# Two halves of TensorE's columns: parts of one sum, or two different results, in the last stage of a two-layer encoder

## The diff under test

In the token units the halves of the columns now hold different results. `att`, `conv`, `merge`: half t holds tile t, all eight k; 16 matmuls of 128 columns take the place of 8 of 256. `in` units go in pairs: pair p has inner tiles 2p and 2p+1, its first unit the k 0 to 3 of both, its second the k 4 to 7; half f holds gate and up of tile 2p+f. Nothing is left to add, so one transposition of 128x128 takes the place of two folds. In the last stage SiLU and gating come ahead of it, on token rows, for two tiles at once: ScalarE applies the norm's factor (`trms`, one per row) and SiLU, VectorE factor and product, TensorE transposes into `pov`, ScalarE copies to `hs`. POOL has no part in it any more. The sum for this norm is made per row, behind the second unit. `last` units put both halves into `ptr`; the end has two copies and four transpositions. The weights in DRAM are laid out for this. The diff, cut:

```diff
+            def rows_of(slot, src, n=1):
+                func(ev[:, slot:slot + n, :].rearrange("p s n -> p (s n)"), src, ACT.Copy).then_inc(rows_out, 1)
+            def silu_pair(p):
+                act.wait_ge(used, LAST0 + 2 * p + 2)
+                if p == 0:
+                    act.wait_ge(rms_ready, ROOT_OF["norm", 3 * DEPTH - 1] + 1)
+                if p >= 2:
+                    act.wait_ge(h_rows, p - 1)
+                func(sg[:, p % 2, 0:P], pair_sums(p, 0), ACT.Silu, scale=trms[:, 0:1]).then_inc(silu_rows, 1)
+            def take_pair(p):
+                act.wait_ge(h_turned, p + 1)
+                func(hs[:, 2 * p:2 * p + 2, :], turned_pair(p).rearrange("p (t n) -> p t n", t=2), ACT.Copy)\
+                    .then_inc(hs_there, 1)
...
-                    if 2 <= t <= KF + 1:
-                        silu(at, t - 2)
+                    if t % 2 == 0 and 2 <= t <= KF:
+                        take_pair(t // 2 - 1)
+                    if t % 2 and t < KF:
+                        silu_pair(t // 2)
                     if u + 1 == len(UNITS):
                         act.wait_ge(used, u + 1)
-                        act.wait_ge(folded, len(BY_TOKEN))
-                        for q in range(KD // 2):
-                            token_sums(q, (ptr, pov)[q // 2][:, q % 2 * 2 * P:(q % 2 + 1) * 2 * P])
+                        for q in range(0, KD // 2, 2):
+                            rows_of(q, ptr[:, q * P:(q + 2) * P], 2)
...
+            def turn_rows(slot, o):
                 pe.wait_ge(taken, o - BANKS + 1)
-                for t in range(2):
-                    ins = mm(po[:, o % BANKS, t * CHUNK:(t + 1) * CHUNK], ev[:, slot, t * P:(t + 1) * P], fold[:, :],
-                             start=True, stop=True)
-                ins.then_inc(folded, 1)
+                nc.tensor.transpose(po[:, o % BANKS, 0:P], ev[:, slot, :], ident[:, :]).then_inc(rows_turned, 1)
...
                 for k in range(KD):
                     if before:
                         before(k)
-                    wt = weights(u)[:, 2 * k:2 * k + 2, :].rearrange("p t n -> p (t n)")
-                    ins = by_token(pscore[:, n % 2, 0:2 * P], operand(k), k, wt, k < 2, k >= KD - 2)
+                    for t, r in enumerate(HALVES):
+                        ins = mm(pscore[r, n % 2, 0:P], operand(k), weights(u)[:, t * KD + k, :], start=k == 0,
+                                 stop=k == KD - 1, skip_group_check=True)
                 return ins
+            def pair_unit(u, w):
+                p, part = w.i // 2, w.i % 2
+                pe.wait_ge(w_in[SLOT_OF[u]], 16 * USE_OF[u])
+                if p >= 2:
+                    pe.wait_ge(h_rows, p - 1)
+                for k in range(part * KD // 2, (part + 1) * KD // 2):
+                    if p == 0:
+                        pe.wait_ge(x_ready, norm_of(w) * KD + k + 1)
+                    for f, r in enumerate(HALVES):
+                        b = k % (KD // 2) * 4 + f * 2
+                        wt = weights(u)[:, b:b + 2, :].rearrange("p b n -> p (b n)")
+                        ins = mm(pscore[r, p % 2, 0:2 * P], normed(norm_of(w), k, cols(MINE)), wt, start=k == 0,
+                                 stop=k == KD - 1, skip_group_check=True)
+                ins.then_inc(used, 1)
+                if w.i == 1:
+                    stat(("norm", norm_of(w)), width(STAGE_COLS[w.at]))
+                if part == 0 and p:
+                    turn_pair(p - 1)
+            def turn_pair(p):
+                if p == 0:
+                    pe.wait_ge(o_done, len(BATCHES[0]) + len(BATCHES[1]))
+                pe.wait_ge(h_rows, p + 1)
+                if p >= 2:
+                    pe.wait_ge(hs_there, p - 1)
+                nc.tensor.transpose(turned_pair(p), gu[:, p % 2, 0, 0:P], ident[:, :]).then_inc(h_turned, 1)
...
-                for half in range(2):
-                    for k in (2 * i, 2 * i + 1):
-                        pe.wait_ge(h_done, LAST * KF + k + 1)
-                        b = k % 2 * KD + half * KD // 2
+                pe.wait_ge(hs_there, w.i + 1)
+                for k in (2 * w.i, 2 * w.i + 1):
+                    for f, r in enumerate(HALVES):
+                        b = k % 2 * KD + f * KD // 2
                         wt = weights(u)[:, b:b + KD // 2, :].rearrange("p m n -> p (m n)")
-                        ins = by_token((ptr, pov)[half], inner_tile(LAST, k), k, wt, k < 2, k >= KF - 2)
+                        ins = mm(ptr[r, :], inner_tile(LAST, k), wt, start=k == 0, stop=k == KF - 1,
+                                 skip_group_check=True)
                 ins.then_inc(used, 1)
-                fold_unit(u - 1)
+                if w.i == 0:
+                    turn_pair(KF // 2 - 1)
                 if u + 1 == len(UNITS):
                     for q in range(KD // 2):
-                        fold_sums(len(BY_TOKEN) + q, q, GROUP_OF[u] + q)
+                        pe.wait_ge(rows_out, len(BY_TOKEN) + q // 2 + 1)
+                        turn_rows(q, GROUP_OF[u] + q)
...
+                if name == ("norm", 3 * DEPTH - 1):
+                    for r in HALVES:
+                        ins = mm(pstat[r, T_STAT:T_STAT + 1], acc[:, 0:w], ones[:, 0:1], start=True, stop=True)
+                    ins.then_inc(stat_ready, 1)
+                    return
...
+            def h_pair(p):
+                dve.wait_ge(silu_rows, p + 1)
+                if p >= 2:
+                    dve.wait_ge(h_turned, p - 1)
+                stt(gu[:, p % 2, 0, 0:P], pair_sums(p, 1), trms[:, 0:1], sg[:, p % 2, 0:P], ALU.mult, ALU.mult)\
+                    .then_inc(h_rows, 1)
...
+                    if kind == "in" and i % 2:
+                        h_pair(i // 2)
                     if u + 1 == len(UNITS):
                         for q in range(KD // 2):
-                            dve.wait_ge(folded, len(BY_TOKEN) + q + 1)
-                            r = resid[:, 2 * q:2 * q + 2, cols(MINE)]
+                            dve.wait_ge(rows_turned, len(BY_TOKEN) + q + 1)
+                            r = resid[:, q:KD:KD // 2, cols(MINE)]
```

More of the change, by code:

```diff
@@ L147 @@
 PLAIN_IN, PLAIN_OUT = (1, 2, 3), (1, 2, 3)
-BY_TOKEN = [u for u, w in enumerate(UNITS) if (w.kind, w.at) in (("in", LAST), ("att", DEPTH - 1))
-            or ((w.kind, w.at) in (("conv", DEPTH - 1), ("merge", DEPTH - 1)) and w.i < KD // 2 - 1)]
+BY_TOKEN = [u for u, w in enumerate(UNITS) if w.at == DEPTH - 1
+            and (w.kind == "att" or w.kind in ("conv", "merge") and w.i < KD // 2 - 1)]
 TOKEN_OF = {u: n for n, u in enumerate(BY_TOKEN)}
@@ L186 @@
     GROUP_OF[_u] = _n
-    _n += not (_w.kind == "last" or _w.kind == "out" and _w.part == 0)
+    _n += not (_w.kind == "last" or (_w.kind, _w.at) == ("in", LAST) or _w.kind == "out" and _w.part == 0)
 def list_banks():
@@ L260, in build @@
         tstd, trms = sb("tstd", [P, 2]), sb("trms", [P, 2])
-        kmask, fold = sb("kmask", [P, 2, KEYS]), sb("fold", [P, CHUNK])
+        kmask = sb("kmask", [P, 2, KEYS])
         gu, sg = sb("gu", [P, 2, 2, NT]), sb("sg", [P, 2, NT])
@@ L442, in all_keys, with pair_sums, turned_pair @@
             return key_cols(l, *KEY_COLS[l])
+        def pair_sums(p, part):
+            return pscore[:, p % 2, part * P:(part + 1) * P]
+        def turned_pair(p):
+            return pov[:, p % 2 * P:(p % 2 + 1) * P]
         def inner_tile(s, t):
@@ L556, in _ @@
                 kind, at, i = w.kind, w.at, w.i
[L557 to L560, removed]
+                if kind == "in" and at < LAST:
                     if at in PLAIN_IN:
@@ L897, in products, with turn_unit @@
                 return ins
[L899 to L907, removed]
[L908 to L914 removed]
+            def turn_rows(slot, o):
+                pe.wait_ge(taken, o - BANKS + 1)
+                nc.tensor.transpose(po[:, o % BANKS, 0:P], ev[:, slot, :], ident[:, :]).then_inc(rows_turned, 1)
+            def turn_unit(u):
                 if u in TOKEN_OF:
[L917 removed]
+                    pe.wait_ge(rows_out, TOKEN_OF[u] + 1)
+                    turn_rows(TOKEN_OF[u] % 2, GROUP_OF[u])
             def token_unit(u, operand, before):
@@ L1146, in _ @@
                     continue
-                if kind in ("in", "out") and u not in TOKEN_OF:
+                if kind == "in" and at == LAST:
+                    pair_unit(u, w)
+                    continue
+                if kind in ("in", "out"):
                     (wide_unit if u in SPLIT_OF else plain_unit)(u, w)
@@ L1245, in inverse @@
                     nc.vector.reciprocal(trms[0:NT - OWN, 1:2], tstd[0:NT - OWN, 1:2])
+                if name == ("norm", 3 * DEPTH - 1):
+                    nc.vector.reciprocal(trms[:, 0:1], tstd[:, 0:1]).then_inc(rms_ready, 1)
+                    dve.wait_ge(rms_ready, ROOT_OF[name] + 1)
+                    return
                 a = NORM_COLS[name[1]][0] if name[0] == "norm" else 0
@@ L1529, in laid_out @@
```

(6 more changed lines are left out.)

42 lines of the change are left out of this document (19 added, 23 removed).

## The computation

```python
x = x + 1/2 * swiglu(rms_norm(x), ffn1_w_in, ffn1_w_out)
h = rms_norm(x)
proj = h @ w_in                         # conv GLU | q | k | v | gate logits
y_a = conv_module(proj[conv]) @ conv_w_out
y_b = window_attention(q, k, v) @ attn_w_out
x = x + (sigmoid(g_A) * y_a + sigmoid(g_B) * y_b) @ w_out
x = x + 1/2 * swiglu(rms_norm(x), ffn2_w_in, ffn2_w_out)

def swiglu(h, w_in, w_out):
    gate, up = split(h @ w_in)
    return (silu(gate) * up) @ w_out
```

## The kernel as it stood

| | |
|---|---|
| time, median of 3 runs | 807.92 us (807.19 to 808.06) |
| the profiled execution | 809.45 us, span of its slowest core (6) 807.9 us |
| spans of the 8 cores | 799.7 to 807.9 us |
| TensorE busy, weight loads | 95%, 88% of the span |
| VectorE, ScalarE, POOL busy | 39%, 38%, 23% |
| read from HBM | 210.92 MB, 261 GB/s over the span |

### Profiler output for the unedited kernel

How to read it: one execution, slowest core, us unless ns; L and a number is a source line. 1 busy time by engine, 2 the same in 40 slices (tenths; PEclk the granted TensorE clock), 3 DMA queues, 4 the chain that set the end, 5 groups by cost and what they waited for, 6 DMA issues and landing times.

```text
span 807.9 us, 19499 instructions; the slowest of 8 cores (799.7 to 807.9 us)
## 1 busy us (share of the span) xinstructions
PE 770.6 (95%) x6824; PEld 708.1 (88%) x6824; DVE 314.1 (39%) x796; ACT 304.3 (38%) x780; POOL 186.5 (23%) x411
## 2 busy tenths in 40 slices
PE   4999999999999999999999999999999697799997
PEld 4999999999989889999999999999999667576653
DVE  3988877742764973221111111111112737321110
ACT  5665555423687875020000011000003769613210
POOL 3211111210576561011110001111001536301110
PEclk9999999999999999999999999999999999899999
DMA  8999446889656456899656999655999997999980
GB/s 245 343 342 328 164 147 193 286 262 330 213 190 210 158 190 231 273 316 342 237 182 212 328 342 345 226 194 184 292 344 344 346 318 248 307 327 347 344 294 14
DMA packets 33763, 212.81 MB, mean 263 GB/s; under 512 B 5250, under 2 KB 5508, under 8 KB 12420
## 3 DMA queue, kind: packets, MB, share of 16 engines
q1 hardware_dynamic: 33348, 211.20, 77.9%
q10 hardware_dynamic: 320, 0.36, 0.1%
HBM read 210.92 MB, written 0.26 MB: 261 GB/s over the span
## 4 chain that ended last, share of the span: by engine, by line
PE 87%; issue 4%; DVE 3%; ACT 3%; POOL 1%; DMA 1%; ACTq 0%; SPq 0%; DVEq 0%; POOLq 0%
PE po L895 35%; PE pscore L895 10%; PE pscore L902 7%; PE po L972 6%; PE ptr L895 5%; PE pscore L972 4%; PE po L974 3%; PE po L910 3%; PE pscore L974 2%; PE ptr L972 2%; PE po L1018 1%; PE ptr L902 1%; PE pov L902 1%; DMA wts<-in_full 1%; POOL acc L513 1%
## 5 line engine op out<-in xcount | busy, mean ns | idle before, releaser
L526 POOL TENSOR_TENSOR cv<-cv,tapped 128x174 f32<-128x174 f32 (+1 forms) x240 | 98.3, 448 | 93.2 <-ACT tapped L751 93.0
L895 PE MATMUL po<-xg,wts 128*128 128x144 f32 (+2 forms) x608 | 84.7, 300 | 0.1
L1209 DVE TENSOR_TENSOR wlo<-wts,whi 128x2048 fp32r<-128x2048 f32 (+1 forms) x37 | 74.1, 2004 | 23.9 <-ACT whi L596 23.6
L895 PEld LDWEIGHTS po<-xg,wts 128*128 128x128 f32 x608 | 82.3, 190 | 0.9 <-issue 0.2
L663 ACT ACTIVATE sg<-gu 128x144 f32<-128x144 f32 (+2 forms) x88 | 27.9, 319 | 145.5 <-DVE gu L1354 144.9
L751 ACT ACTIVATE tapped<-ub,prm 128x174 f32<-128x174 f32 (+1 forms) x240 | 78.7, 387 | 4.6 <-POOL cv L526 1.9
L596 ACT ACTIVATE whi<-wts 128x2048 fp32r<-128x2048 f32 (+1 forms) x37 | 62.5, 1688 | 23.9 <-PE po L974 11.4
L895 PE MATMUL po<-xc,wts 128*64 128x64 f32 (+2 forms) x1024 | 65.1, 247 | 6.3 <-issue 6.3
L895 PEld LDWEIGHTS po<-xc,wts 128*64 128x64 f32 (+1 forms) x1024 | 63.2, 154 | 7.7 <-issue 7.0
L1281 DVE SCALAR_TENSOR_TENSOR pstat<-ub,prm,pstat 128x174 f32<-128x174 f32 (+1 forms) x232 | 61.3, 340 | 0.1
L630 ACT ACTIVATE sq<-resid 128x144 f32<-128x144 f32 (+2 forms) x48 | 14.3, 323 | 124.2 <-DVE resid L1452 40.6
(11 more groups left out here) (262 smaller groups left out, 1464.7 us busy)
## 6 DMA issues: line engine op xcount, KB each, us to landing
wts<-in_full SPq DMA_DIRECT2D x112, 1024.0 KB, 11.5
slot_h<-in_full SPq DMA_DIRECT2D x30, 1024.0 KB, 12.2
wts<-in_halves_w SPq DMA_DIRECT2D x35, 704.0 KB, 4.2
slot_m<-in_full SPq DMA_DIRECT2D x18, 1024.0 KB, 10.7
slot_x<-in_full SPq DMA_DIRECT2D x6, 1024.0 KB, 13.8
slot_m<-in_halves_w SPq DMA_DIRECT2D x6, 704.0 KB, 4.9
slot_h<-in_halves_w SPq DMA_DIRECT2D x5, 704.0 KB, 4.1
slot_x<-in_halves_w SPq DMA_DIRECT2D x2, 704.0 KB, 4.0
```

Source lines behind the costliest of these rows:

```text
L526: tt(mb[l].cv[:, j, 0:w], mb[l].cv[:, j, 0:w], mb[l].tapped[:, n % TAPPED, 0:w], ALU.add).then_inc(tap_added, 1)
L895: ins = mm(dst[f, :], weights(u)[:, b, f], operand(k), start=begin and n == 0, stop=last and n == len(blocks) - 1, skip_group_check=True)
L1209: tt(wlo[:, s, 0:n, :], weights(u)[:, 0:n, :], whi[:, s, 0:n, :].bitcast(F32), ALU.subtract)\
```

## On the chip

The kernel now needs 1.4% less time.

The changed kernel takes 796.15 us (median of three executions, 795.43 to 796.71); the kernel before took 807.63 in the same session (median of four, 807.19 to 808.06). The ratio is 0.9858, 95% interval [0.9844, 0.9873], or some 11.5 us less. Predicted was 795.7, 12.2 less. Executions in which the cores of one half of the chip show a lower granted clock over their whole length are left out of all times and ratios here, such as a fourth of 903.48 us (with it the median is 796.43), and where the profiled execution is one, what is said of it comes from the other cores.

A forecast was written before the change was run, and what follows sets the result against it. TensorE was taken to set the end, with weight transfers close behind. In units -11.9, entry -1.4 and +2.5, token units -0.7, end -0.7 sum to -12.2 us, from 807.92 to 795.7; range 792.5 to 801.5.

The forecast's parts named there:

- In units: Last stage: 22 fold groups of 0.74 us go, 11 transpositions of 0.40 (0.11 record, 0.29 passage) come; -11.9 us.
- Entry: Start of the last stage: earlier norm sum gives -1.4 us, TensorE idle at the first transposition costs +2.5.
- Token units: Ten att, conv, merge units: -0.30 us each, -3.0 together, reduced by late instructions to -0.7.
- The supply term: Token units: doubled instructions arrive late behind weight DMAs, demand equals supply; 2.3 us of cost.
- End: After the last matmuls: two copies and four transpositions replace four copies and eight folds, additions finish earlier; -0.7 us.
- the 0 for the output DMAs: End of the kernel: output DMAs move as many bytes in the same pieces, so no change in time.
- Supply is no limit: Rival: token units gain the full 3.0 us, total -14.5, weights become the limit; 793.4 us, chance 0.16.
- the 793: Floor in us from the last weights' landing, which the last unit would just meet if instruction supply were no limit.
- Supply is the limit: Rival: three to four instruction packets late by 1.5 us, clock halved after one; token part +3.3, 799.7 us, chance 0.17.
- the passage is the whole price: Rival: a fold group or transposition costs 0.74 us whatever is in it; 7.1 us less gain, 802.8 us, chance 0.08.
- the halves no longer overlap: Rival: in the 43 token units column halves stop overlapping, a unit takes 3.44 us; 870 us, chance 0.04.

The follow-up runs named there:

- runs 7 and 8: Changed kernel plus a second, unused transposition per pair, behind the first (7) or alone behind the pair's other unit (8); pair period 3.98 and 4.27 us, without it 3.86.
- run 6: Changed kernel, but from the middle of stage 2's in units on, units in ten of 18 slots transfer 1 of 16 weight blocks; 786.64 us, one execution.
- late_and_early_2: Changed kernel with turns one unit later and the root's table loaded ahead of the norm's sum, measured again on another chip; 794.59, 795.25, 796.24 us, ratio 0.9854.
- runs 1 to 3: Changed kernel with turns one unit later (796.77 to 799.54 us), root's table loaded ahead of the sum (796.56 to 798.03), or both (796.25 to 799.59).
- run 4: Changed kernel with turns one unit later, root's table loaded early, and last units transferring 8 of 16 weight blocks; 790.36, 790.42, 791.71 us, ratio 0.9798.
- run 3: Changed kernel with turns one unit later and the root's table loaded ahead of the norm's sum; 796.25 to 799.59 us.

## Review

### Why the prediction held, and where it did not

Core 6 before against core 4 after, the slowest of each, step by step. Of the 14.1 us between their spans, 3.5 lie ahead of the first att unit, in unchanged code, and are no part of this.

- *In units.* Predicted -11.9. Measured as what is left of the in and last units (75.03 to 66.02, -9.01) without the three entry items below: -9.01 + 1.53 - 2.53 - 1.69 = -11.70. Right; the pair is 3.86 for 3.84, and runs 7 and 8 measure its two parts. That ScalarE and VectorE hide under the next unit is right too: no turn after the first waits.
- *Entry.* The gain from an earlier sum: the second unit began 3.40 after the first; now the third begins 725.09 - 721.50 = 3.59 after it, so 3.40 + 1.72 - 3.59 = 1.53 for the predicted 1.4. The idle is 2.53 for 2.5. **The step failed in what follows it**: the idle was priced at its own length, and on six of eight cores the clock fell to half behind it, another 1.69 (5.29 - 3.60). The prediction looked at the clock only behind an idle of supply.
- *Token units.* Priced at -0.30 each. From the third att unit to the first in unit the core before takes 24.66 (701.49 to 726.15), now 721.50 - 698.37 = 23.13, of which 0.81 is idle: the eight units gave 24.66 - 23.13 + 0.81 = 2.34, or 0.29 each. The first two gave nothing on core 4 (698.37 - 692.33 = 6.04, for 5.63): they run at half clock behind an idle of 2.80 in the last gate unit, as they did before the change behind 4.17. **The supply term was mis-sized**: 2.3 predicted, 0.81 of idle here, and the part fell by 1.75 in the mean of the cores where 0.7 was predicted. The mechanism is the right one as far as run 6 goes; demand equal to supply was read as one late packet after another, and it was one short idle.
- *End.* -0.7 predicted, -0.44 between these cores and -0.18 in the mean, with a scatter of half a microsecond between cores. The additions gave what was predicted (the last one ends 3.16 - 2.28 = 0.88 earlier). **What failed is the 0 for the output DMAs**: they move the same bytes, but SP issues them one behind another, in 3.06 instead of 1.95 on these cores, and the last goes out no earlier than before. Why an issue takes longer now is not shown.
- *Rivals.* "Supply is no limit" is not what happened (the token part fell by 1.75, between its 3.0 and the forecast's 0.7, and TensorE kept the end), but its floor is real, and higher than the 793: the lowest median of a version that computes everything is 795.25 (late_and_early_2). All that takes TensorE time away from here on (runs 1 to 3) turns into waits for weights, and run 4 shows that these take it. "Supply is the limit" is out by the 0.81, "the passage is the whole price" by runs 7 and 8, "the halves no longer overlap" by the first in unit's 723.27 - 721.50 = 1.77.

So 795.7 came near the measured time in part by luck: two errors of the sum cancel, 1.7 of clock left out and about 1.5 of supply too much.

What stays open: why the same idle of 2.53 lowers the clock on five to seven cores of a chip and not on the others, and why the cores moved 1 to 2% fewer bytes per microsecond in run 3, which ran on another chip than the changed kernel.

### What to carry to other kernels

When two resources are both full, work out first how far the second one lets the first come forward: here 0.5 to 3.4 us were left behind the change, so of two changes worth 12 and 4 us on TensorE the first shows and the second does not. An idle of the engine that sets the end costs its length and what the clock does behind it; look in the stretches for the granted clock behind idles of that length before pricing one. Price a small matmul by what its neighbours are: the same transposition took 0.11 us behind another and 0.40 between matmuls on column halves.

### What the runs showed of the hardware that was not expected

The clock does not fall on every core behind the same idle: with 2.53 us it fell on six, seven, five and none of eight cores in four executions (the none with light weight transfers), at a price of 1.5 to 1.7 us; behind 0.8 and 1.3 us at the first turn it fell on no core that was read, behind 1.91 us in merge 3 on one. And idle that nothing releases, read here as late instructions, depends on what else the DMA queues carry: 8.8 to 14.5 us per core with the weights, 0 to 2.4 with about half the bytes, for the same instructions.
